# Moving the index and gate copies of an expert loop from ScalarE to GpSimd, and the transpose to the head of VectorE's turn

## The chip, the cores and the metric

The kernel runs on one core of one Trainium2 chip. The metric is the device time of one execution in microseconds (us); the time before is 1584.63 us, the median of three runs (1583.18 to 1586.41).

## The reference, cut to what matters

One decoder layer (1024 tokens, model width 1024): a gated recurrence and a short convolution, an output projection, and then a mixture of 64 small experts, top 8 for each token, beside a shared one. The change touches the routed experts alone. For each of them, in the words of the reference:

```
xb = xt[tok_idx]
yb = swiglu(xb, w_gate_e[e], w_up_e[e], w_down_e[e])
return yb * g[:, None]
...
routed = zeros_like(xt).at[src_tok].add(y_rows)
```

`swiglu` is `(silu(x @ w_gate) * (x @ w_up)) @ w_down`, with weights of 1024x256, 1024x256 and 256x1024 in float32, 3 MB for an expert.

## The kernel before, in words

Two earlier phases end at about 700 us of the profile with a table of work items: 65 in these data, each one expert with up to 160 token slots. For item n the tables in SBUF hold a column of row indices (`K.idx` for slots 0 to 127, `K.quart` for quarter rows, 5 columns an item) and of gate factors (`K.gate[0]` and `K.gate[1]`). `K.XQ[q]` is written by the profile as wi, `K.quart` and the rest as tables.

`phase_experts` runs the items through five engines, each with its own program and in its own order; q is n modulo 2, and nearly all buffers are doubled by q. In its turn n:

- **SyncE** loads the gate and up weights of item n+3 once the gate/up matmuls of item n+1 are done, and the down weights of item n+2 once `low_down(n)` and the rest of item n are done.
- **GpSimd** (POOL) issues `gather(q, n+4)`, five indirect DMAs (`gather_runs`) that fetch the rows of item n+4 into `XQ[q]`, after `turned(n+2)` has emptied that buffer; then `add_rows(n)`: an indirect DMA with add from `YF[q]` (slots 128 to 159) and one from `YE[q]` (slots 0 to 127) into the sum `acc_rows` in HBM. Since two items may add to one row, it waits first until both adds of item n-1 have landed (`s_ad`), and then for the indices (`s_si`) and for ScalarE's results (`s_yk`, `s_ya`).
- **TensorE** does the 64 gate/up matmul passes of item n+1 (L1696), then `down_rest(n)` (L1707, slots 128 to 159) and `down(n)` (L1718 to L1720). `down_rest(n)` waits for `low_down(n)` of VectorE; the gate/up matmuls of item n+2 wait for `turned(n+2)`.
- **ScalarE** (ACT): `high_down(n)` (L1764, WH), `sigmoid(0, n+1)`, `gather_rows(n+4)` (L1752), `sigmoid(1, n+1)`, `add_index(n)` (L1758, L1759), `evict_rest(n)` (L1773, YF) and twice `evict(n)` (L1778, YE). `gather_rows` waits until the gather of item n+2 has landed and copies the five index columns of item n+4 from the tables to `gi[q]`, which the indirect DMAs read. `add_index` waits until the adds of item n-2 have landed and copies two index columns to `si[q]`. The evictions read their scale straight from `K.gate` at column n.
- **VectorE** (DVE): `low_down(n)` (L1837, WL, 128x2048 with both inputs in SBUF), `hidden(0, n+1)`, `turned(n+2)` (L1832, XS: the transpose of the gathered rows), `hidden(1, n+1)`.

In the last three turns `add_index(n)` is given a count that stands for the adds of item n-1. When the last add has landed, SyncE reads the sums back, and a final normalisation writes the output.

Of the kernel before, what the change touches and what calls it, by code (L numbers as in the profile page):

```python
# [12 lines left out]
P = 128  # L13
# [1508 lines left out]
def phase_experts(nc, ins, K, xn2_d, acc_d, out):  # L1522
# [3 lines left out]
    with ExitStack() as ctx:  # L1526
# [19 lines left out]
        si = [(sb(f"sia{i}", [P, 1], I32), sb(f"sib{i}", [P, 1], I32)) for i in two]  # L1546
        quarters_d = xn2_d.rearrange("r (b n) -> (r b) n", b=QUARTERS)
# [9 lines left out]
        s_ad = sem("rows_added")  # L1557
# [12 lines left out]
        turn = {e: sem(f"turn_{e}") for e in ("sp", "pool", "dve", "act")}  # L1570
# [53 lines left out]
        def _(pool):  # L1624
            def gather(q, n):

                pool.wait_ge(s_gi, n - 1)
                pool.sem_inc(turn["pool"], 1)
                pool.wait_ge(s_xk, n - 1)
                pool.sem_inc(turn["pool"], 1)  # L1630
                gather_runs(q, [gi[q][:, s:s + 1] for s in range(RUNS)])
# [6 lines left out]

            def add_rows(n, q):

                if not isinstance(n, int) or n > 0:
                    pool.wait_ge(s_ad, n * 32)
                    pool.sem_inc(turn["pool"], 1)
                pool.wait_ge(s_si, n + 1)
                pool.sem_inc(turn["pool"], 1)
                pool.wait_ge(s_yk, n + 2)
                pool.sem_inc(turn["pool"], 1)
                pool.indirect_dma_start(acc_q, bass.IndirectOffsetOnAxis(ap=si[q][1][:, :], axis=0), YF[q][:, :], None,  # L1648
                                        compute_op=ALU.add,
                                        bounds_check=QUARTERS * T - 1, oob_is_err=False).then_inc(s_ad, 16)  # L1650
                pool.wait_ge(s_ya, n * 2 + 4)
                pool.sem_inc(turn["pool"], 1)
                pool.indirect_dma_start(acc_d, bass.IndirectOffsetOnAxis(ap=si[q][0][:, :], axis=0), YE[q][:, :], None,  # L1653
                                        compute_op=ALU.add,
                                        bounds_check=T - 1, oob_is_err=False).then_inc(s_ad, 16)

            def turn_(i, q, ahead):
                n = i * 2 + q
                if ahead >= 2:
                    gather(q, n + 4)  # L1660
                add_rows(n, q)

            gather_runs(1, [K.quart[:, RUNS + s:RUNS + s + 1] for s in range(RUNS)])
            for q in two:
                gather(q, 2 + q)
# [79 lines left out]
        def _(act):  # L1745
# [3 lines left out]
            def gather_rows(q, n, landed):  # L1749
                act.wait_ge(s_g[q], landed)  # L1750
                act.sem_inc(turn["act"], 1)
                act.activation(gi[q][:, :], K.quart[:, bass.ds(n * RUNS, RUNS)], ACT.Copy).then_inc(s_gi, 1)  # L1752

            def add_index(q, n, added):
                if added is not None:
                    act.wait_ge(s_ad, added)
                    act.sem_inc(turn["act"], 1)
                act.activation(si[q][0][:, :], K.idx[:, bass.ds(n, 1)], ACT.Copy)  # L1758
                act.activation(si[q][1][:, :], K.quart[:, bass.ds(n * RUNS + (RUNS - 1), 1)], ACT.Copy).then_inc(s_si, 1)  # L1759

# [9 lines left out]
            def evict_rest(q, n):  # L1770
                act.wait_ge(s_yr, n + 1)
                act.sem_inc(turn["act"], 1)
                act.activation(YF[q][:, :], yr[:, :], ACT.Copy, scale=K.gate[1][:, bass.ds(n, 1)]).then_inc(s_yk, 1)  # L1773

            def evict(q, n, g):
                act.wait_ge(s_y, n * 2 + (g + 4))
                act.sem_inc(turn["act"], 1)
                act.activation(YE[q][:, 512 * g:512 * g + 512], yp[g][:, :], ACT.Copy, scale=K.gate[0][:, bass.ds(n, 1)]).then_inc(s_ya, 1)  # L1778

            def turn_(i, q, ahead, added):  # L1780
# [3 lines left out]
                if ahead >= 1:  # L1784
                    sigmoid(0, n + 1)
                if ahead >= 3:
                    gather_rows(q, n + 4, i * LANDED + 2 * LANDED)
# [4 lines left out]
                add_index(q, n, added)  # L1792
# [4 lines left out]
            for q in two:  # L1797
                gather_rows(q, 2 + q, LANDED)
# [3 lines left out]
            for q in two:  # L1802
                turn_(0, q, 3, None)
            with act.Fori(0, last - 1) as i:
                for q in two:
                    turn_(i + 1, q, 3, i * 64 + (q + 1) * 32)
            turn_(last, 0, 2, last * 64)
            turn_(last, 1, 1, last * 64 + 32)
            turn_(last + 1, 0, 0, last * 64 + 64)
# [13 lines left out]
        def _(dve):  # L1823
# [26 lines left out]
            def turn_(i, q, ahead):  # L1850
                n, o = i * 2 + q, 1 - q
                low_down(q, n)
                if ahead >= 1:
                    hidden(0, o, n + 1)
                if ahead >= 2:
                    turned(q, n + 2, i * LANDED + 2 * LANDED)
                if ahead >= 1:
                    hidden(1, o, n + 1)
# [65 lines left out]
```

## Time and profile before

| | us |
|---|---|
| time, median of 3 runs | 1584.63 |
| time of the profiled execution | 1584.63 |
| span of the profiled execution, first to last instruction | 1582.8 |
| TensorE busy | 1493.2 (94%) |
| VectorE busy | 917.3 (58%) |
| GpSimd busy | 827.1 (52%) |
| ScalarE busy | 583.5 (37%) |

Busy times are of matmuls, weight loads, vector instructions and, on GpSimd, the writing of the descriptors of indirect DMAs. Waiting, register work and the transfers themselves are not in them. Rows of a timeline give start, duration, engine, line, operation, output<-input, and in brackets the idle time before with what ended it. L1648 with YF is the first instruction of the adds of an item, L1653 with YE the second.

### The profile page before, as it was taken

How to read it: one execution, taken by the hardware profiler on the slowest of the kernel's cores; microseconds unless marked ns; L12 is line 12 of the kernel's file. 1: busy time of each engine (PE TensorE's matmuls, PEld its weight loads, DVE VectorE, ACT ScalarE, POOL GpSimd, SP SyncE). 2: the span in 40 equal slices, each digit the busy share in tenths (PEclk: the TensorE clock that was granted, in tenths of full speed). 3: DMA queues.
4: the chain of work that ended last, by engine and by line, in shares of the span. 5: the costliest groups of instructions: out<-in, count | busy, mean ns of one | idle time of the engine just before them, and what ended most of it. 6: DMA issues, size and time to landing. Idle time of an engine off the chain costs nothing.

```text
span 1582.8 us, 28826 instructions
## 1 busy us (share of the span) xinstructions
PE 1493.2 (94%) x9554; PEld 1275.7 (81%) x9554; DVE 917.3 (58%) x1595; ACT 583.5 (37%) x1052; POOL 827.1 (52%) x697
## 2 busy tenths in 40 slices
PE   6999999999979999978999999999999999999980
PEld 5799989899834675757999988999998889999970
DVE  4333787888867866444555555555555555555542
ACT  6433544544344231102333333343333333333333
POOL 0332154260501323344777777777777777777751
PEclk9999999999989999999999999999999999999985
DMA  5389421121070011436999999999999999999966
GB/s 188 101 265 305 175 81 53 53 78 54 28 296 31 14 54 54 161 124 240 325 339 340 343 336 341 346 342 343 349 341 343 339 340 349 343 344 335 345 188 228
DMA packets 104440, 366.20 MB, mean 231 GB/s; under 512 B 25975, under 2 KB 36120, under 8 KB 83406
## 3 DMA queue, kind: packets, MB, share of 16 engines
q1 hardware_dynamic: 60622, 246.60, 41.3%
q0 software_dynamic: 43776, 119.07, 27.1%
q8 instruction: 23, 0.38, 0.1%
q14 instruction: 19, 0.16, 0.0%
HBM read 300.68 MB, written 73.91 MB: 237 GB/s over the span
## 4 chain that ended last, share of the span: by engine, by line
PE 46%; POOL 3%; issue 3%; DMA 2%; DVE 1%; ACT 0%; POOLq 0%; ACTq 0%; DVEq 0%; SPq 0%; another core or an unknown queue 0%
PE gu L1696 32%; PE ype L1718 4%; PE yrest L1707 4%; PE ype L1720 3%; PE ype L1719 3%; POOL wi L1636 2%; DMA acc_rows<-YE,sia 2%; DVE A L1879 1%; POOL acc_rows L1653 0%; POOL acc_rows L1648 0%; DMA A<-acc_rows 0%; DVE XS L1832 0%; DVE WL L1837 0%; ACT WH L1764 0%; ACT YE L1778 0%
## 5 line engine op out<-in xcount | busy, mean ns | idle before, releaser
L1696 PE MATMUL gu<-XS,place 128*128 128x160 f32 x4160 | 581.4, 300 | 10.6 <-issue 5.5
L1696 PEld LDWEIGHTS gu<-XS,place 128*128 128x128 f32 x4160 | 576.5, 191 | 17.5 <-issue 6.8
L1636 POOL DMA_INDIRECT wi<-xn_rows,gi x320 | 396.3, 1239 | 114.6 <-issue 96.9
L1837 DVE TENSOR_TENSOR WL<-place,WH 128x2048 fp32r<-128x2048 f32 x65 | 149.1, 2294 | 332.8 <-ACT WH L1764 239.7
L1832 DVE STREAM_TRANSPOSE XS<-wi 128x1280 f32<-128x1280 f32 x65 | 165.7, 2549 | 9.3 <-DMA wi<-xn_rows,tables 6.0
L1648 POOL DMA_INDIRECT acc_rows<-YF,sib x65 | 105.3, 1619 | 106.3 <-ACT YF L1773 72.1
L1123 POOL DMA_INDIRECT slot_table<-pay,si x64 | 62.1, 970 | 174.0 <-DVEq L1432 159.4
L1768 ACT ACTIVATE SS<-gu 128x160 f32<-128x160 f32 x130 | 39.4, 303 | 272.8 <-PE gu L1696 228.8
L1764 ACT ACTIVATE WH<-place 128x2048 fp32r<-128x2048 f32 x65 | 124.2, 1911 | 0.5 <-issue 0.5
L1653 POOL DMA_INDIRECT acc_rows<-YE,sia x65 | 103.8, 1597 | 21.7 <-issue 19.7
L1718 PE MATMUL ype<-WH,hidh 128*128 128x512 f32 x260 | 109.2, 420 | 0.0
L1720 PE MATMUL ype<-WH,hidr 128*128 128x512 f32 x260 | 102.6, 395 | 0.0
L1719 PE MATMUL ype<-WL,hidh 128*128 128x512 f32 x260 | 102.5, 394 | 0.0
L1778 ACT ACTIVATE YE<-ype,tables 128x512 f32<-128x512 f32 x130 | 83.4, 684 | 29.9 <-PE ype L1720 17.8
L1758 ACT ACTIVATE sia<-tables 128x1 int32 (+1 forms) x65 | 13.2, 203 | 183.1 <-DMA acc_rows<-YE,sia 151.1
L1718 PEld LDWEIGHTS ype<-WH,hidh 128*128 128x128 f32 x260 | 49.3, 189 | 35.5 <-issue 26.7
L1707 PE MATMUL yrest<-place,HF 128*32 128x256 f32 x1040 | 70.4, 389 | 6.4 <-DVE WL L1837 6.4
L1161 PE MATMUL op<-wo,place 128*128 128x512 f32 x128 | 61.4, 625 | 8.6 <-DVE place L1370 5.9
L367 PE MATMUL bank<-xT_high,wf_parts 128*128 128x384 f32 (+2 forms) x192 | 67.2, 350 | 0.0
L368 PE MATMUL bank<-xT_low,wf_parts 128*128 128x384 f32 (+2 forms) x192 | 64.9, 338 | 0.0
L369 PE MATMUL bank<-xT_high,wf_parts 128*128 128x384 f32 (+2 forms) x192 | 64.6, 337 | 0.0
L465 PEld LDWEIGHTS sc<-wi 128*128 128x128 f32 x448 | 56.1, 191 | 8.4 <-issue 5.7
(297 smaller groups left out, 2519.9 us busy)
## 6 DMA issues: line engine op xcount, KB each, us to landing
place<-in_w_gate_e SPq DMA_DIRECT2D x65, 1024.0 KB
place<-in_w_up_e SPq DMA_DIRECT2D x65, 1024.0 KB
place<-in_w_down_e SPq DMA_DIRECT2D x65, 1024.0 KB
place<-in_w_in POOLq DMA_DIRECT2D x16, 512.0 KB, 7.0
late_parts<-wq_parts POOLq DMA_DIRECT2D x8, 1024.0 KB, 6.0
late_parts<-xn_parts POOLq DMA_DIRECT2D x8, 1024.0 KB, 5.9
wf_parts<-late_parts POOLq DMA_DIRECT2D x8, 1024.0 KB, 5.1
w_low<-late_parts POOLq DMA_DIRECT2D x8, 1024.0 KB, 5.2
```

Source lines behind the costliest of these rows:

```text
L1636: pool.indirect_dma_start(XQ[q][:, s * DQ:(s + 1) * DQ], None, quarters_d, bass.IndirectOffsetOnAxis(ap=index[s], axis=0)).then_inc(s_g[q] ...
L1648: pool.indirect_dma_start(acc_q, bass.IndirectOffsetOnAxis(ap=si[q][1][:, :], axis=0), YF[q][:, :], None, compute_op=ALU.add, bounds_check ...
L1653: pool.indirect_dma_start(acc_d, bass.IndirectOffsetOnAxis(ap=si[q][0][:, :], axis=0), YE[q][:, :], None, compute_op=ALU.add, bounds_check ...
L1696: last = pe.matmul(gu[f][:, k, :], raw[:, t, f * P:f * P + P], XS[:, q, t, :], start=(t == 0), stop=(t == KT - 1))
L1707: last = pe.matmul(yr[j * CAP1:(j + 1) * CAP1, :], HF[q][:, f, P:CAP], raw[:, f, j * DQ:(j + 1) * DQ], start=(f == 0), stop=(f == 1), tile ...
L1718: pe.matmul(yp[g][:, :], hh, high[:, f, cols], start=(f == 0), stop=False)
L1719: pe.matmul(yp[g][:, :], hh, low[:, f, cols], start=False, stop=False)
L1720: last = pe.matmul(yp[g][:, :], hl, high[:, f, cols], start=False, stop=(f == 1))
L1764: act.activation(WH[q][:, :], WR[q][2][:, :], ACT.Copy).then_inc(s_dhi, 1)
L1778: act.activation(YE[q][:, 512 * g:512 * g + 512], yp[g][:, :], ACT.Copy, scale=K.gate[0][:, bass.ds(n, 1)]).then_inc(s_ya, 1)
L1832: nc.vector.transpose(XS[:, q, :, :].rearrange("p t (s j) -> p s t j", s=RUNS), XQ[q].rearrange("p (s i t) -> p s t i", s=RUNS, t=KT)).the ...
L1837: tt(WL[q][:, :], WR[q][2][:, :], WH[q][:, :].bitcast(F32), ALU.subtract).then_inc(s_dlo, 1)
```

## The change

GpSimd makes its own copies of the indices: `gi[q]` in `gather`, `si[q]` in `add_rows`, each followed by a wait for the copy. It also copies the two gate columns of the next item to new tiles `gt`, from which ScalarE's evictions now take their scale. ScalarE loses `gather_rows` and `add_index`; its evictions wait for the gates (`s_gt`) and for a count `s_free` that GpSimd raises once the adds of the item before have landed. The wait for the landed gather moves to GpSimd. On VectorE, `turned(n+2)` moves from between the two `hidden` to the head of the turn, before `low_down(n)`.

```
@@ -1624,9 +1625,8 @@
             def gather(q, n):
 
+                pool.tensor_copy(gi[q][:, :], K.quart[:, bass.ds(n * RUNS, RUNS)]).then_inc(s_gi, 1)
                 pool.wait_ge(s_gi, n - 1)
-                pool.sem_inc(turn["pool"], 1)
-                pool.wait_ge(s_xk, n - 1)
                 pool.sem_inc(turn["pool"], 1)
                 gather_runs(q, [gi[q][:, s:s + 1] for s in range(RUNS)])
@@ -1636,12 +1636,19 @@
+            def gates(n, q):
+                for r in two:
+                    last = pool.tensor_copy(gt[q][r][:, :], K.gate[r][:, bass.ds(n, 1)])
+                last.then_inc(s_gt, 1)
+
             def add_rows(n, q):
 
+                pool.tensor_copy(si[q][0][:, :], K.idx[:, bass.ds(n, 1)]).then_inc(s_si, 1)
+                pool.tensor_copy(si[q][1][:, :], K.quart[:, bass.ds(n * RUNS + (RUNS - 1), 1)]).then_inc(s_si, 1)
                 if not isinstance(n, int) or n > 0:
                     pool.wait_ge(s_ad, n * 32)
-                    pool.sem_inc(turn["pool"], 1)
-                pool.wait_ge(s_si, n + 1)
+                    pool.sem_inc(s_free, 1)
+                pool.wait_ge(s_si, n * 2 + 2)
                 pool.sem_inc(turn["pool"], 1)
                 pool.wait_ge(s_yk, n + 2)
@@ -1656,12 +1663,22 @@
             def turn_(i, q, ahead):
                 n = i * 2 + q
+                if ahead >= 1:
+                    gates(n + 1, 1 - q)
                 if ahead >= 2:
+                    pool.wait_ge(s_g[q], i * LANDED + 2 * LANDED)
+                    pool.sem_inc(turn["pool"], 1)
+                    pool.wait_ge(s_xk, n + 3)
+                    pool.sem_inc(turn["pool"], 1)
                     gather(q, n + 4)
                 add_rows(n, q)
 
+            pool.sem_inc(s_free, 2)
             gather_runs(1, [K.quart[:, RUNS + s:RUNS + s + 1] for s in range(RUNS)])
+            gates(0, 0)
             for q in two:
+                pool.wait_ge(s_g[q], LANDED)
+                pool.wait_ge(s_xk, q + 1)
                 gather(q, 2 + q)
@@ -1768,45 +1773,37 @@
             def evict_rest(q, n):
+                act.wait_ge(s_gt, n + 1)
+                act.wait_ge(s_free, n + 1)
                 act.wait_ge(s_yr, n + 1)
-                act.sem_inc(turn["act"], 1)
-                act.activation(YF[q][:, :], yr[:, :], ACT.Copy, scale=K.gate[1][:, bass.ds(n, 1)]).then_inc(s_yk, 1)
+                act.activation(YF[q][:, :], yr[:, :], ACT.Copy, scale=gt[q][1][:, 0:1]).then_inc(s_yk, 1)
...
-                if ahead >= 3:
-                    gather_rows(q, n + 4, i * LANDED + 2 * LANDED)
...
-                add_index(q, n, added)
                 evict_rest(q, n)
@@ -1849,12 +1846,11 @@
             def turn_(i, q, ahead):
                 n, o = i * 2 + q, 1 - q
+                if ahead >= 2:
+                    turned(q, n + 2, i * LANDED + 2 * LANDED)
                 low_down(q, n)
                 if ahead >= 1:
                     hidden(0, o, n + 1)
-                if ahead >= 2:
-                    turned(q, n + 2, i * LANDED + 2 * LANDED)
-                if ahead >= 1:
                     hidden(1, o, n + 1)
```

## Rows read from the trace of the kernel before

**Rows 1.** Windows: stretch, its length, busy us of PE, PEld, DVE, ACT, POOL, clock, DMA share, GB/s

```profile
1390.00:1490.00 100.00, 100.00 (x730) 89.98 (x729) 54.30 (x80) 36.49 (x72) 73.56 (x55) 1.00 1.01 340
1490.00:1540.00 50.00, 43.56 (x311) 37.92 (x311) 23.58 (x36) 15.53 (x30) 29.96 (x22) 0.92 0.80 245
```

**Rows 2.** Groups by line and form, 760 to 1540 us: busy, mean ns, idle before

```profile
L1636 POOL DMA_INDIRECT wi<-xn_rows,gi x300 | 375.3, 1251 | 91.4 <-issue 91.4
...
L1758 ACT ACTIVATE sia<-tables 128x1 int32 x61 | 12.4, 203 | 176.1 <-DMA acc_rows<-YE,sia 144.1 <-issue 32.0
```

**Rows 3.** Timeline, one steady turn (n = 15), from 914 to 937 us

```profile
914.14 8.85 PE L1696 MATMUL gu<-XS,place 128*128 128x160 f32 x64
915.20 1.62 POOL L1648 DMA_INDIRECT acc_rows<-YF,sib  x1 [0.85 <-ACT YF L1773]
917.13 1.59 POOL L1653 DMA_INDIRECT acc_rows<-YE,sia  x1 [0.30 <-issue]
919.03 1.01 POOL L1636 DMA_INDIRECT wi<-xn_rows,gi  x1 [0.30 <-issue]
919.96 2.29 DVE L1837 TENSOR_TENSOR WL<-place,WH 128x2048 fp32r<-128x2048 f32 x1 [6.42 <-ACT WH L1764]
920.34 2.76 POOL L1636 DMA_INDIRECT wi<-xn_rows,gi  x1 [0.30 <-issue]
923.52 2.66 DVE L1832 STREAM_TRANSPOSE XS<-wi 128x1280 f32<-128x1280 f32 x1
...
925.92 0.95 POOL L1636 DMA_INDIRECT wi<-xn_rows,gi  x1 [0.30 <-issue]
...
926.78 8.85 PE L1696 MATMUL gu<-XS,place 128*128 128x160 f32 x64
...
927.96 1.63 POOL L1648 DMA_INDIRECT acc_rows<-YF,sib  x1 [1.10 <-ACT YF L1773]
...
933.86 0.21 ACT L1752 ACTIVATE gi<-tables 128x5 int32 x1 [2.23 <-DMA wi<-xn_rows,gi]
935.57 1.07 PE L1707 MATMUL yrest<-place,HF 128*32 128x256 f32 x16
```

**Rows 4.** GpSimd's sequencer, line of the count after the wait for landed adds

```profile
L1643 POOLq EVENT_SEMAPHORE  x1: 17/17/17, 926.8 to 926.8; - x1
```

**Rows 5.** Timeline, first turns of the stage (GpSimd and VectorE)

```profile
724.90 0.29 DVE L1848 TENSOR_TENSOR hidr<-HF,hidh 128x128 fp32r<-128x128 f32 x1
...
730.39 2.50 DVE L1832 STREAM_TRANSPOSE XS<-wi 128x1280 f32<-128x1280 f32 x1
...
733.70 0.94 POOL L1636 DMA_INDIRECT wi<-xn_rows,gi  x1 [13.04 <-DVE XS L1832]
...
739.94 1.63 POOL L1648 DMA_INDIRECT acc_rows<-YF,sib  x1 [0.30 <-issue]
```

**Rows 6.** Timeline of GpSimd, the first adds of items 2 and 7

```profile
771.34 1.62 POOL L1648 DMA_INDIRECT acc_rows<-YF,sib  x1 [2.96 <-issue]
...
837.96 1.62 POOL L1648 DMA_INDIRECT acc_rows<-YF,sib  x1 [1.28 <-issue]
```

**Rows 7.** Timeline, last turns of the stage

```profile
1521.63 1.62 POOL L1648 DMA_INDIRECT acc_rows<-YF,sib  x1 [1.40 <-issue]
...
1529.92 0.20 ACT L1758 ACTIVATE sia<-tables 128x1 int32 x1 [12.43 <-DMA acc_rows<-YE,sia]
...
1533.42 1.56 POOL L1653 DMA_INDIRECT acc_rows<-YE,sia  x1 [0.30 <-issue]
...
1539.63 0.20 ACT L1758 ACTIVATE sia<-tables 128x1 int32 x1 [3.78 <-DMA acc_rows<-YE,sia]
...
1552.70 1.56 POOL L1648 DMA_INDIRECT acc_rows<-YF,sib  x1 [6.36 <-ACT YF L1773]
```

**Rows 8.** Timeline of GpSimd: its smallest instructions

```profile
438.93 0.13 POOL L1109 IOTA rowc<- 128x1 f32 x1
439.00 0.19 POOL L1110 IOTA e<- 128x64 f32 x1
```

More of the change, by code:

```diff
@@ L1546, in phase_experts @@
         si = [(sb(f"sia{i}", [P, 1], I32), sb(f"sib{i}", [P, 1], I32)) for i in two]
+        gt = [(sb(f"gta{i}", [P, 1]), sb(f"gtb{i}", [P, 1])) for i in two]
         quarters_d = xn2_d.rearrange("r (b n) -> (r b) n", b=QUARTERS)
@@ L1556, in phase_experts @@
         s_g = K.s_g
-        s_ad = sem("rows_added")
+        s_gt, s_ad, s_free = sem("gates_set"), sem("rows_added"), sem("rows_free")
         s_xk = sem("x_turned")
@@ L1569, in phase_experts @@
         outv = out.rearrange("b (j p) n -> p (b j) n", p=P)
-        turn = {e: sem(f"turn_{e}") for e in ("sp", "pool", "dve", "act")}
+        turn = {e: sem(f"turn_{e}") for e in ("sp", "pool", "dve")}
         block = ctx.enter_context(nc.Block())
@@ L1747, in _ @@
             act.sem_inc(s_yk, 1)
-            def gather_rows(q, n, landed):
-                act.wait_ge(s_g[q], landed)
-                act.sem_inc(turn["act"], 1)
[L1752 to L1759, printed above, removed]
             def high_down(q, n, loads):
@@ L1770, in evict_rest, with turn_ @@
             def evict_rest(q, n):
+                act.wait_ge(s_gt, n + 1)
+                act.wait_ge(s_free, n + 1)
                 act.wait_ge(s_yr, n + 1)
-                act.sem_inc(turn["act"], 1)
-                act.activation(YF[q][:, :], yr[:, :], ACT.Copy, scale=K.gate[1][:, bass.ds(n, 1)]).then_inc(s_yk, 1)
+                act.activation(YF[q][:, :], yr[:, :], ACT.Copy, scale=gt[q][1][:, 0:1]).then_inc(s_yk, 1)
             def evict(q, n, g):
                 act.wait_ge(s_y, n * 2 + (g + 4))
-                act.sem_inc(turn["act"], 1)
-                act.activation(YE[q][:, 512 * g:512 * g + 512], yp[g][:, :], ACT.Copy, scale=K.gate[0][:, bass.ds(n, 1)]).then_inc(s_ya, 1)
-            def turn_(i, q, ahead, added):
+                act.activation(YE[q][:, 512 * g:512 * g + 512], yp[g][:, :], ACT.Copy, scale=gt[q][0][:, 0:1]).then_inc(s_ya, 1)
+            def turn_(i, q, ahead):
                 n = i * 2 + q
@@ L1795, in turn_ @@
                     evict(q, n, g)
-            for q in two:
-                gather_rows(q, 2 + q, LANDED)
             sigmoid(0, 0)
@@ L1801, in _ @@
             last = pairs(act)
-            for q in two:
-                turn_(0, q, 3, None)
-            with act.Fori(0, last - 1) as i:
+            with act.Fori(0, last) as i:
                 for q in two:
[L1806 to L1809, printed above, removed]
+                    turn_(i, q, 2)
+            turn_(last, 0, 2)
+            turn_(last, 1, 1)
+            turn_(last + 1, 0, 0)
             act.activation(rt[:, 0:1], K.eps[:, 0:1], ACT.Sqrt).then_inc(s_r, 1)
@@ L1854, in turn_ @@
                     hidden(0, o, n + 1)
-                if ahead >= 2:
-                    turned(q, n + 2, i * LANDED + 2 * LANDED)
-                if ahead >= 1:
                     hidden(1, o, n + 1)
```

## The prediction

> **What bounds the kernel now.** I read the windows first. From about 740 us on, TensorE is busy for the whole of every stretch, at a granted clock of 1.00 (the 2.4 GHz level), until the last turns, where 50 us hold 43.56 busy; the DMA share is 1.01 [rows 1]. In the timeline the gate/up matmuls start at 914.14 and 926.78: a turn takes 12.64 us, and TensorE sets it [rows 3]. ScalarE is busy for 36 of 100 us [rows 1], so what it gives up buys nothing by its length.
>
> Then I read what stands just behind TensorE. GpSimd's cycle, from one YF add to the next, is 12.76 us in the same turn (915.20 to 927.96) [rows 3]. The reader is to see three things in it. Its chain is a circle: an add of item n waits until the adds of item n-1 have landed, the add issued until 918.72 landed at 926.8, 8.1 us later [rows 4], and the next began at 927.96. Inside that wait five gathers are issued (919.03 to 926.87), so GpSimd has only about 1 us between the end of its issuing and the next add. And one gather of five takes 2.76 us in place of 0.95: it overlaps WL (919.96 to 922.25) and ends 0.85 us after it [rows 3]. Over 300 gathers the mean is 1251 ns [rows 2], so this costs 5 x (1.25 - 0.95) = 1.5 us a turn.
>
> Last, the slack toward TensorE. The transpose XS ends at 926.18, and the gate/up matmuls that need it start at 926.78 [rows 3]: 0.6 us. A slower GpSimd has nearly nothing to eat there.
>
> **The change part by part.** *ScalarE* loses three copies of 0.2 us [rows 2] and its waits for landed transfers. Its evictions now wait for `s_free`, which GpSimd raises on the same landing that ScalarE waited for. In mid-stage that is worth nothing, since TensorE's rest matmuls need only the eviction of the item before. I cost it at nothing; the cover is those 12.64 us, and if it were gone a late eviction would cost its own lateness.
>
> *VectorE* does XS before WL. Today the gather whose issuing ends at 926.87 is seen landed at 933.86, that is 7.0 us later, and the rest matmuls of that turn run at 935.57 [rows 3]. With the new order XS (2.5) and WL (2.3) both lie between: 933.86 + 4.8 = 938.7, so 3.1 us too late. It is paid once, not each turn: TensorE slips until GpSimd is 3.1 us less behind, and then both go at the slower one's pace. But it removes the last slack, so that GpSimd's cycle becomes TensorE's. Further, if GpSimd is no more than that far behind, its adds meet the weight loads at another time. In the ramp of the old kernel, when it was less far behind, its cycle was (837.96 - 771.34)/5 = 13.3 us [rows 6], so a cycle above 12.64 needs no copies at all there.
>
> *GpSimd* gets five copies and two waits for its own copies. No row shows a copy on GpSimd. The nearest are its 128x1 fills, which start 0.07 us after one another [rows 8], and ScalarE's copy of the same column, 0.20 us [rows 2]. I take 0.10, nearer the fill since it is the same engine: 0.5 for five, bounds 0.35 and 1.0. By the Trainium skill (Perfetto Trace Analysis, GPSIMD Engine Instruction) a GpSimd instruction is to be timed by the spacing of starts and not by its reported duration; by the durations in the rows (0.13 and 0.19) the five would be 0.65 to 0.95.
>
> The dearer part is what the waits do. Issued in a row, the indirect DMAs stand 0.30 apart [rows 3]. After a wait, the first begins later: XS ended at 732.89 and the gather began at 733.70, 0.8 us [rows 5]; the count after the landed add stands at 926.8 and the add began at 927.96, 1.1 us through three waits [rows 3, 4]. In the new order the wait for `gi` can only pass when the copy has run, and the copy stands behind the YE add in GpSimd's own line; the wait for `si` stands behind the fifth gather in the same way. So there is one break of 0.8 ahead of the gathers and one of 0.9 ahead of the adds, and neither lies under the landing of the adds any more.
>
> The new cycle by issue alone: adds 1.62 + 0.30 + 1.59 = 3.51; copies 0.5; break 0.8; gathers 5 x 0.95 + 4 x 0.30 = 5.95; hold by WL 1.5; break 0.9. Sum 13.16 us. By landing it is 3.51 + 8.1 + 1.1 = 12.7, so issue is now the longer. Bounds: with the hold falling into a break, copies at 0.35 and a second break of 0.3 it is 11.0, so that landing decides (12.7 to 12.8); with copies at 1.0 it is 13.7.
>
> The hold is kept, since with XS first WL runs after a landing that comes some 7 us after the fifth gather, and a cycle later that is again amid the gathers.
>
> On the hold the Trainium skill (SBUF — State Buffer, Who interferes with whom) says that a VectorE instruction with two SBUF inputs contends with a GpSimd instruction that reads SBUF, and that whichever starts second is blocked altogether. By that rule the new copies, which read SBUF, can be held as well. The trace agrees with it for the gather: 2.76 us beside WL, 0.95 elsewhere [rows 3].
>
> *The start.* XS of item 2 now follows `hidden(1, 0)` (ends 725.19) instead of standing behind WL: it ends at 727.7, not 732.89 [rows 5]. With the copy and the break the gathers start at 728.6; WL (727.7 to 730.0) holds the first until 730.9, the other four take 5.0, copies and break 1.1: first add at 737.0 in place of 739.94, a head start of 2.9.
>
> *The tail.* In the last turns ScalarE waits for the adds of the item just before (12.43 us at 1529.92, which stops TensorE too), and each next add waits for ScalarE: from the YF add at 1521.63 to the last at 1552.70 it is 31.07 for three cycles [rows 7]. Now only the adds are chained: 1.56 + 0.30 + 1.56 = 3.4 of issue, 4.65 of landing (1534.98 to 1539.63) and a break of 0.9 make 9.0, three times 27.0. Gain 4.
>
> **The sum.** From the last YF add to the end of the span it is 1582.8 - 1552.7 = 30.1. Before: 739.94 + 61 cycles of 12.815 (to 1521.63) + 31.07 + 30.1 = 1582.8. After: 737.0 + 61 x 13.16 + 27.0 + 30.1 = 1596.9. The profiled execution's time is 1.8 over its span and is itself the median of the runs, so 1598.7, put at 1599. The break-even cycle is 12.93: within 0.2% (3.2 us, about what a measurement of this kernel can tell from no change) lie cycles from 12.88 to 12.98.
>
> **The rivals.**
> - *Faster: the landing of the adds still sets GpSimd's cycle.* If WL mostly falls into the new breaks, issue is under 12.7, and the cycle stays at the old mean of 12.815. Then 737.0 + 781.7 + 57.1 + 1.8 = 1578. It is decided below 12.88. For it: the two breaks are new room into which WL can fall. Against: TensorE's slack goes, and the old ramp ran at 13.3 [rows 6]. Its floor is TensorE: the gate/up matmuls of item 64 start at 926.78 + 47 x 12.64 = 1520.9; 8.85, twice 3.8 and the eviction (1.4) lead to 1538.8, where the YE add now stands at 1554.6, so 1569.
> - *The breaks and copies cost more.* Copies held behind WL or at 0.2 us each: cycle 13.6 to 13.7, 1625 to 1631.
> - *No difference:* cycle 12.88 to 12.98, where the start and tail pay for the cycle.
> - *It doesn't remove what it seems to:* ScalarE's waits were off the path, save at the tail. That is in all cases.
>
> **How the numbers follow.** Forecast, slower by issue at a cycle of 12.98 to 13.55: 0.50, time 1599 (1588 to 1622). Dearer breaks, over 1622: 0.14. No difference: 0.09. Faster: 0.27, of which 0.05 under 1571. The range 1571 to 1624 leaves out some 0.18; cases of both signs hold much, and the likeliest one's own range stands above. Slower 0.64, same 0.09, faster 0.27.
>
> **What would show it.** The spacing of YF adds about 13.2 in mid-stage; the first gather of a turn over 1 us after the YE add's end, and the YF add over 1 us after the last gather's; TensorE in windows of 100 us busy only about 96, its turn 13.2, stalled ahead of L1707 by WL; one gather in five still near 2.5 us; the first YF add near 737; the last three cycles at 9.0; ScalarE idle more and never first in a chain. I am wrong if issuing overlaps the waits after all (breaks of 0.3), or if the landing shrinks as GpSimd slows and holds move out of the gathers.

## The result and the profile after

| | before | after |
|---|---|---|
| time, median of 4 runs each, taken together | 1585.52 | 1637.58 (1635.55 to 1638.66) |
| ratio to before | | 1.0326, 95% interval 1.0305 to 1.0348 |
| span of the profiled execution | 1582.8 | 1638.8 |

The change makes the kernel 3.3% slower, against a forecast of 0.9%, and the time is above the range. The sign and the engine that sets the time came out as forecast; the size did not, and neither did the step that VectorE's new order is paid for once. All ratios below are of runs in the chip's faster state; one run of the kernel without the gate copies took 5394 us and is in no ratio.

Windows of the kernel after (columns as in [rows 1]), of two stretches in mid-stage, with the sum of six from 890 to 1490 us:

```profile
1090.00:1190.00 100.00, 91.49 (x672) 81.62 (x671) 51.14 (x76) 30.13 (x43) 75.36 (x88) 1.00 0.97 317
1190.00:1290.00 100.00, 94.06 (x676) 84.32 (x673) 48.98 (x75) 32.94 (x46) 75.35 (x88) 1.00 0.94 318
...
sum 600.00, PE 554.82 PEld 497.12 DVE 297.13 ACT 185.39 POOL 451.30; mean PE 92.47 PEld 82.85 DVE 49.52 ACT 30.90 POOL 75.22
```

TensorE, busy for all of such a stretch before [rows 1], now misses 7.5 us of 100 on the mean of the six, at a granted clock of 1.00 (0.98 in two of them). What it misses stands in the groups by line of 760 to 1590 us (columns as in [rows 2]):

```profile
L1636 POOL DMA_INDIRECT wi<-xn_rows,gi x297 | 383.1, 1290 | 123.0 <-issue 71.9 <-POOL gi L1628 48.3 <-DMA acc_rows<-YE,sia 2.7
...
L1655 POOL DMA_INDIRECT acc_rows<-YF,sib x61 | 99.1, 1624 | 65.9 <-issue 26.7 <-POOL sib L1647 23.5 <-ACT YF L1779 8.7
...
L1724 PE MATMUL yrest<-place,HF 128*32 128x256 f32 x976 | 68.2, 398 | 54.7 <-DVE WL L1834 54.7
L1641 POOL COPY gta<-tables 128x1 f32 x60 | 47.7, 795 | 0.0
```

TensorE waits 54.7 us for WL, ahead of the rest matmuls. WL stands behind XS, and XS waits for gathered rows, so this is GpSimd's lateness passed on. GpSimd itself waits 48.3 us for its own copy of `gi` and 23.5 us for its own copy of `sib`: these are the two new waits, 0.82 and 0.39 us a turn in this account, which puts each wait down to what ended last.

One turn in the timeline of the kernel after, the answer to [rows 3], and below it GpSimd's adds in the last turns, the answer to [rows 7]:

```profile
1001.02 1.62 POOL L1655 DMA_INDIRECT acc_rows<-YF,sib  x1 [0.98 <-POOL sib L1647]
1002.95 1.58 POOL L1660 DMA_INDIRECT acc_rows<-YE,sia  x1 [0.30 <-issue]
1003.96 0.76 POOL L1641 COPY gta<-tables 128x1 f32 x1
1004.08 0.75 POOL L1641 COPY gtb<-tables 128x1 f32 x1
1004.20 0.76 POOL L1628 COPY gi<-tables 128x5 int32 x1
1005.78 1.02 POOL L1636 DMA_INDIRECT wi<-xn_rows,gi  x1 [0.83 <-POOL gi L1628]
...
1006.94 2.50 DVE L1829 STREAM_TRANSPOSE XS<-wi 128x1280 f32<-128x1280 f32 x1 [8.04 <-DMA wi<-xn_rows,gi]
1009.36 2.25 DVE L1834 TENSOR_TENSOR WL<-place,WH 128x2048 fp32r<-128x2048 f32 x1
...
1009.64 2.78 POOL L1636 DMA_INDIRECT wi<-xn_rows,gi  x1 [0.30 <-issue]
...
1011.85 1.93 PE L1724 MATMUL yrest<-place,HF 128*32 128x256 f32 x16 [2.58 <-DVE WL L1834]
...
1012.73 0.98 POOL L1636 DMA_INDIRECT wi<-xn_rows,gi  x1 [0.31 <-issue]
1013.72 0.20 POOL L1646 COPY sia<-tables 128x1 int32 x1
1013.86 0.17 POOL L1647 COPY sib<-tables 128x1 int32 x1
1015.09 1.62 POOL L1655 DMA_INDIRECT acc_rows<-YF,sib  x1 [1.05 <-ACT YF L1779]
...
1578.84 1.62 POOL L1655 DMA_INDIRECT acc_rows<-YF,sib  x1 [0.98 <-ACT YE L1783]
...
1588.19 1.58 POOL L1655 DMA_INDIRECT acc_rows<-YF,sib  x1 [3.59 <-issue]
1590.08 3.39 POOL L1660 DMA_INDIRECT acc_rows<-YE,sia  x1 [0.30 <-issue]
...
1599.13 1.57 POOL L1655 DMA_INDIRECT acc_rows<-YF,sib  x1 [5.13 <-ACT YE L1783]
...
1608.36 1.57 POOL L1655 DMA_INDIRECT acc_rows<-YF,sib  x1 [5.49 <-issue]
```

The turn takes 14.07 us here. From the end of the YE add (1004.53) to the first gather it is 1.25 us; the fourth gather meets WL and takes 2.78 in place of 0.95; from the end of the last gather (1013.71) to the next YF add it is 1.38, of which 1.05 stand behind the last copy. XS and WL stand back to back, and the rest matmuls start 0.24 us after WL, stopped for 2.58 us.

**The account.** The first YF add moved from 739.94 to 736.31 (-3.6); 61 cycles took 842.5 us (to 1578.84) in place of 781.7 (+60.8); the last three took 29.5 in place of 31.1 (-1.6); from the last YF add to the end it is 30.4 in place of 30.1 (+0.3). The sum is 56, the difference of the two spans.

The tables below split GpSimd's cycle, by the rows of GpSimd's timeline, into four parts that add up to it. *Adds*: start of the YF add to end of the YE add. *Gap*: from there to the first gather. *Gathers*: to the end of the fifth. *To add*: from there to the next YF add. *Distance* is how far the YF add of an item starts behind TensorE's rest matmuls of that item. Means from item 12 to item 59:

| kernel | cycle | adds | gap | gathers | to add | distance |
|---|---|---|---|---|---|---|
| before | 12.62 | 3.52 | 0.30 | 7.46 | 1.34 | 16.8 |
| after, predicted | 13.16 | 3.51 | 1.1 | 7.45 | 1.1 | |
| after | 13.75 | 3.51 | 1.29 | 7.60 | 1.34 | 17.9 |

### The profile page after: what moved, and what is told of

Read it like the earlier page. It is cut to its first block, busy times and chain, and to the rows that moved or that the text cites. A ratio compares the mean times of both kernels' runs of the same rounds, so it can differ in the third digit from the quotient of the medians.

```text
span 1638.8 us, 28709 instructions
## 1 busy us (share of the span) xinstructions
PE 1498.1 (91%) x9554; PEld 1276.1 (78%) x9554; DVE 909.0 (55%) x1595; ACT 562.4 (34%) x858; POOL 891.6 (54%) x1021
## 4 chain that ended last, share of the span: by engine, by line
POOL 25%; issue 18%; DMA 10%; POOLq 2%; PE 1%; DVE 1%; ACT 0%; DVEq 0%; ACTq 0%; SPq 0%
POOL wi L1636 16%; DMA acc_rows<-YE,sia 9%; POOL acc_rows L1660 4%; POOL acc_rows L1655 2%; POOL sia L1646 1%; POOL gta L1641 1%; DVE A L1875 1%; PE gu L1713 1%; DMA wi<-xn_rows,gi 1%; POOL sib L1647 0%; POOL gi L1628 0%; POOL gtb L1641 0%; POOLq L1628 0%; DMA A<-acc_rows 0%; POOLq L1687 0%
## 5 line engine op out<-in xcount | busy, mean ns | idle before, releaser
L1636 POOL DMA_INDIRECT wi<-xn_rows,gi x320 | 408.1, 1275 | 132.5 <-issue 77.4
L1783 ACT ACTIVATE YE<-ype,gta 128x512 f32<-128x512 f32 x130 | 89.4, 689 | 102.6 <-PE ype L1737 102.1
L1724 PEld LDWEIGHTS yrest<-place,HF 128*32 128x32 f32 x1040 | 28.3, 111 | 80.9 <-issue 70.5
L1779 ACT ACTIVATE YF<-yrest,gtb 128x256 f32<-128x256 f32 x65 | 31.0, 476 | 127.1 <-PE yrest L1724 83.8
```

The source lines that it names most:

```text
L1636: pool.indirect_dma_start(XQ[q][:, s * DQ:(s + 1) * DQ], None, quarters_d, bass.IndirectOffsetOnAxis(ap=index[s], axis=0)).then_inc(s_g[q] ...
L1724: last = pe.matmul(yr[j * CAP1:(j + 1) * CAP1, :], HF[q][:, f, P:CAP], raw[:, f, j * DQ:(j + 1) * DQ], start=(f == 0), stop=(f == 1), tile ...
```

## The experiments

Theory A is the prediction's: GpSimd's own issuing (copies, the two waits right behind them, a gather held by WL) is the longest thing in the turn. The rival B was that VectorE's order does it, through the landing of the gathers; C, that WL's hold on GpSimd does it.

### The order put back

The kernel after, with `turned(n+2)` again between the two `hidden`.

```
-                if ahead >= 2:
-                    turned(q, n + 2, i * LANDED + 2 * LANDED)
                 low_down(q, n)
                 if ahead >= 1:
                     hidden(0, o, n + 1)
+                if ahead >= 2:
+                    turned(q, n + 2, i * LANDED + 2 * LANDED)
+                if ahead >= 1:
                     hidden(1, o, n + 1)
```

> The changed kernel with VectorE's order of before (the transpose between the two hidden steps); all copies and waits on GpSimd stay. Theory A (GpSimd's own issuing with its two breaks sets the cycle: 3.51 adds + 1.29 to the first gather + 7.61 gathers + 1.34 to the next add = 13.76 us): cycle 13.6 to 13.8, time 1622 to 1638, at most one slip of some us less. Rival B (with the transpose first the slack toward TensorE is gone and the landing at small distance sets the cycle): cycle under 13.1, time under 1600.

Measured: ratio 1.0335 (1.0307 to 1.0364), cycle 13.81. Putting the order back gives nothing back, as A has it and B does not. But the parts are others: adds 4.15, gap 1.76, gathers 6.12, to add 1.78, distance 22.6. Three rows of its timeline:

```profile
1259.97 1.83 POOL L1641 COPY gta<-tables 128x1 f32 x1
...
1262.88 1.07 POOL L1636 DMA_INDIRECT wi<-xn_rows,gi  x1 [0.83 <-POOL gi L1628]
...
1271.11 1.62 POOL L1655 DMA_INDIRECT acc_rows<-YF,sib  x1 [1.82 <-ACT YE L1783]
```

The five gathers are free of WL here, and a copy or an add is held instead. The hold moves and does not go. In 14 of the 47 turns the next add also comes more than 1.45 us after the last gather (up to 5.33), so at this distance issuing alone is not the whole account.

### The order alone

The kernel before, with only VectorE's turn in the new order (the same lines the other way round).

> The kernel before with the transpose at the head of VectorE's turn, nothing else. Theory A: the cycle stays with the landing of the adds, 12.6 to 12.8, time 1585 to 1595 (one slip of some 3 us). Rival B: the cycle is 13.3 as in the ramp of the kernel before, time about 1620.

Measured: ratio 1.0049 (1.0023 to 1.0076), the ten runs from 1585.11 to 1601.94 us. I had 12.6 to 12.8 for the cycle and got two stretches: items 8 to 28 at 12.78 and a distance of 6.1, then, after one turn of 17 us, items 31 to 59 at 13.08 and a distance of 16.0. So the order by itself costs 0.5%, and not only once. (Three of the ten runs took 1585 to 1587 us and seven 1594 to 1602; the profiled one is of the seven.) In the slow stretch WL ends 0.24 us ahead of the rest matmuls in many turns, as in the kernel after.

### Both index copies moved ahead of their waits

The kernel after, but `gi` of the next item is copied behind the gathers of this turn, and `sia`, `sib` are copied ahead of the gathers. All five copies remain; no wait stands right behind its copy. (`next_index` and `add_index` hold the copy lines of the kernel after, the first with the wait for the landed gather.)

```
-                pool.tensor_copy(gi[q][:, :], K.quart[...]).then_inc(s_gi, 1)
...
+                add_index(n, q)
                 if ahead >= 2:
-                    pool.wait_ge(s_g[q], i * LANDED + 2 * LANDED)
...
                     pool.wait_ge(s_xk, n + 3)
...
                     gather(q, n + 4)
+                    next_index(1 - q, n + 5, i * LANDED + (2 + q) * LANDED)
```

> The changed kernel with the same five copies on GpSimd a stage earlier: the copy to gi is issued behind the gathers of the turn before, the two to si ahead of the gathers, so that no wait for a copy stands right behind it. Theory A (the breaks, not the copies, are the price): to the first gather 0.5 to 0.7, to the add the rest of the landing, cycle 12.6 to 12.9, time 1575 to 1595. Rival B (order of VectorE): cycle stays at 13.3 or more, time over 1610. Rival C (the copies themselves are dear, at their reported 0.8 us): cycle over 13.3 too, with the gap to the first gather still over 1.0.

Measured: ratio 1.0166 (1.0138 to 1.0193), half of the loss gone with the same work on GpSimd. That is less than A had (cycle 12.6 to 12.9, time to 1595): the cycle is 13.35 and the time 1612.55 us, which B's numbers fit. So this run alone does not tell the two apart; the next one shows that both have a part. Items 31 to 59 go at 13.10, with a gap of 0.69. Before that, items 8 to 28 go at 13.40 with a distance of 6.4, where a copy meets WL. Three rows of its timeline:

```profile
1098.95 2.29 DVE L1842 TENSOR_TENSOR WL<-place,WH 128x2048 fp32r<-128x2048 f32 x1 [5.03 <-issue]
...
1099.01 2.27 POOL L1649 COPY gta<-tables 128x1 f32 x1
1101.23 0.18 POOL L1649 COPY gtb<-tables 128x1 f32 x1
```

A copy of 128x1 that starts 0.06 us after WL lasts as long as WL, 2.27 us. The Trainium skill (SBUF — State Buffer, Who interferes with whom) has it that whichever of the two starts first keeps the shared ports for its whole length, and the other is blocked. For a copy that starts second the trace agrees: 2.27 us, and 0.18 for the copy that follows WL. WL itself is never held in these runs: uncut it takes 2.23 to 2.38 us in all of them, also where it starts inside a running add (at 1016.53, shown below).

### Copies ahead, and the order put back

Both edits above in one kernel.

> The changed kernel with the copies a stage earlier and VectorE's order of before. Theory A: cycle as in the kernel before, 12.6 to 12.7, tail shorter by some 4 us, first add earlier by 0 to 5 us: time 1576 to 1588. Rival B of the run with the copies ahead (there the order capped the distance at 16.5 us and the landing took 13.1 at that distance): here the cap is gone and the cycle falls from 13.15 to 12.6. If it stays at 13.1, the order was not what held it.

Measured: ratio 1.0032 (1.0015 to 1.0049), cycle 12.89: adds 3.52, gap 1.23, gathers 7.07, to add 1.06, distance 16.7. I had 12.6 to 12.7. With the waits out of the way the order does matter: 13.35 on the whole with it new, 12.89 with it old. Putting it back alone did nothing; that fits a cycle that is the longer of two things, of which the waits were the longer, but no run shows it in this form.

### The gate copies left out

The kernel after, where ScalarE's evictions read `K.gate` directly again.

```
-                    last = pool.tensor_copy(gt[q][r][:, :], K.gate[r][:, bass.ds(n, 1)])
-                last.then_inc(s_gt, 1)
+                pool.sem_inc(s_gt, 1)
...
-                act.activation(YF[q][:, :], yr[:, :], ACT.Copy, scale=gt[q][1][:, 0:1])
+                act.activation(YF[q][:, :], yr[:, :], ACT.Copy, scale=K.gate[1][:, bass.ds(n, 1)])
```

> The changed kernel without the two gate copies; the evictions read their scale from the table as before. Theory A: the two cost their spacing, 0.1 us each, so cycle 13.5 to 13.65, time 1624 to 1634. Rival C (they cost their reported 0.79 us each): cycle 12.6 to 12.8, time under 1600.

Measured: ratio 1.0267 (1.0237 to 1.0297), cycle 13.54, gap 1.06 in place of 1.29. Two copies that meet no WL cost 0.23 us a turn, 0.12 each, which is also the spacing of their starts (1003.96, 1004.08), and not the 0.76 us that each is shown to last. This bears out the rule of the Trainium skill that the prediction leaned on (Perfetto Trace Analysis, GPSIMD Engine Instruction).

### Three copies, no wait behind them

The kernel with the copies ahead and the order put back, its two gate copies left out as well.

> The kernel of the changed version with the index copies moved ahead (the gather indices behind the gathers of the turn before, the add indices ahead of the gathers), VectorE in the order of before, and now without the two gate copies: GpSimd runs three copies a turn and no wait stands right behind a copy it needs. Theory A (issue sets the cycle while it is the longer, the landing of the adds at 12.7 to 12.8 below that; each gate copy costs 0.1, and can be held by the low-part subtraction): cycle 12.7 to 12.85 against 12.89 with the gate copies, ratio 0.997 to 1.002; the gap ahead of the first gather 0.45 to 0.5 when nothing is held. Rival (the held copy, not the copies' count, keeps the cycle at 12.9: another copy is then held in its place): cycle 12.9 again, ratio 1.003, with a gap of over 2 us ahead of the gathers in many turns.

Measured: ratio 1.0028 (1.0011 to 1.0044), cycle 12.89, the same as with five copies. Here the rival was right: the gap is 0.47 in the turns where nothing is held and 1.6 to 2.5 in the others, since the copy of `sia` now stands where that of `gta` stood and is held in its place. So what the copies cost depends more on whether one of them meets WL than on how many there are.

### Spare copies in the kernel before

Five copies into unused tiles at the places of the new ones, once with a wait right behind each group, once with only a wait, ahead of the first copy, for the copies of the turn before.

```
+                    for k in two:
+                        pool.tensor_copy(dm[k][:, 0:1], K.idx[:, bass.ds(n + 1, 1)])
+                    pool.tensor_copy(dm[2 + q][:, :], K.quart[...]).then_inc(s_dm, 1)
+                    pool.wait_ge(s_dm, n * 2 + 1)
...
                     gather(q, n + 4)
+                    pool.tensor_copy(dm[4][:, 0:1], K.idx[:, bass.ds(n, 1)])
+                    pool.tensor_copy(dm[5][:, 0:1], K.idx[:, bass.ds(n, 1)]).then_inc(s_dm, 1)
+                    pool.wait_ge(s_dm, n * 2 + 2)
...
                 add_rows(n, q)
```

> The kernel before with five spare copies on GpSimd (three ahead of the gathers, two behind them) into tiles that nobody reads, each group followed by a wait for its copy; ScalarE's own copies and waits and VectorE's order stay as before. Theory A (the breaks set the cycle by themselves): gap from the last add to the first gather 1.3 us, from the last gather to the next add 1.3, cycle 13.6 to 13.8, time 1625 to 1640. Rival B (the moved waits between the engines and VectorE's order are needed): cycle under 13.2, time under 1605.

> The same five spare copies on GpSimd, with no wait for them right behind. Theory A: gap to the first gather 0.5 to 0.7, the landing of the adds still sets the cycle, 12.6 to 12.75, time 1584 to 1592. Rival C (the copies themselves are the price): cycle over 13.2.

Measured: with the waits 1.0631 (1.0601 to 1.0661) and a cycle of 14.43; without, 1.0092 (1.0074 to 1.0111) and 12.96. The waits make most of it, which is A. Both lie above A's numbers. Without the waits I had 12.6 to 12.75 and a gap of 0.5 to 0.7; the gap is 1.31, since in about half of the turns WL holds a copy (up to 2.92 us). With them the parts are adds 4.21, gap 2.13, gathers 6.08 and to add 2.00, and 14.43 is more than the change itself gives in either order (13.75, 13.81). ScalarE's copies still wait for landings there as before; whether that is the rest was not separated. This run says which of the two is dear, and not how dear in the kernel after.

### WL cut short

The kernel after, `low_down` over 64 of its 2048 columns; the low part of the other columns is zero and left out of the result.

```
-                tt(WL[q][:, :], WR[q][2][:, :], WH[q][:, :].bitcast(F32), ALU.subtract)
+                tt(WL[q][:, 0:64], WR[q][2][:, 0:64], WH[q][:, 0:64].bitcast(F32), ALU.subtract)
```

> The changed kernel with low_down cut from 2048 to 64 columns (WL is zeroed once; the small correction that the rest of it carries is left out of the result). Theory A with the hold as a term: the held gather goes from some 2.6 us back to 0.95 to 1.0, the gathers of a turn take 6.0 to 6.1 in place of 7.61, cycle 12.1 by issue, so that the landing decides: 12.6 to 12.9, time 1580 to 1600. Rival D (the long gather has another cause, as room in the queue): gathers stay at 7.6, cycle 13.7.

Measured: ratio 0.9904 (0.9884 to 0.9924), cycle 12.72: adds 3.85, gap 1.31, gathers 6.08, to add 1.47. The group of the gathers in this run:

```profile
L1636 POOL DMA_INDIRECT wi<-xn_rows,gi x296 | 287.6, 972 | 122.6 <-issue 71.9 <-POOL gi L1628 48.3 <-DMA acc_rows<-YE,sia 2.4
```

972 ns in place of 1290: WL's hold is 5 x 0.32 = 1.6 us of a turn. The gap keeps its 1.31 and the wait for `gi` its 48.3 us, and TensorE is busy for 399.51 of 400 us (1000 to 1400). The cut also takes 2 us from VectorE's turn, which this run does not separate from the hold. So C names a real term, larger than the 1.13 us a turn that the change adds, but it was there before too (gathers 7.46), and it is the breaks that were added.

### One wait at a time

To see which of the two waits matters, each was taken off its copy alone, first in the old order of VectorE, then in the new. "Scatter" means that `sia` and `sib` are copied ahead of the gathers, "gather" that `gi` is copied behind those of the turn before; each is the half of the edit shown above.

> The changed version with VectorE in the order of before and only the two add-index copies moved ahead of the gathers: of the two waits that stand right behind their copies, the one ahead of the gathers stays, the one ahead of the adds is gone. The anchors are this order with both waits (cycle 13.81) and with neither (12.89). Theory A (each break costs its own time, about 1 us, and the cycle is the longer of issue and landing): gap from the last gather to the YF add 0.35 when the adds have landed, cycle 12.9 to 13.2, ratio 1.003 to 1.014. Rival (GpSimd is slowed by the copies as such, wherever they stand): cycle 13.6 to 13.8, ratio 1.028 or more.

> The same with only the gather-index copy moved, behind the gathers of the turn before: the wait ahead of the gathers no longer stands behind its copy, the one ahead of the adds does. Theory A: gap from the YE add to the first gather 0.6 to 0.7 when nothing is held, gap to the YF add about 1.3, cycle 13.0 to 13.3, ratio 1.006 to 1.018, so that the sum of what the two moves save, each against 13.81, is more than the 0.92 that both save together (the landing cuts the second saving off). Rival (only one of the two breaks matters): one of these two runs is at 13.8 and the other at 12.9.

> The changed version, its VectorE order kept, with only the gather-index copy moved behind the gathers of the turn before: GpSimd is that of the run in the old order which reached a cycle of 12.65, and only VectorE's order differs from it. Theory A with the order as a second bound (with the transpose ahead of the low part the gathers must have landed earlier, so GpSimd can be only some 16 to 18 us behind TensorE, and two kernels at that bound went at 13.14): cycle 13.1 to 13.2, ratio 1.010 to 1.019. Rival (the order costs nothing once the copy and its wait no longer stand ahead of the gathers): cycle 12.65, ratio 0.996 to 0.999.

> The changed version, its order kept, with only the add-index copies moved ahead of the gathers: the wait ahead of the gathers stays. Theory A (this wait and the hold are what is dear, the other wait only adds its own gap where the adds have landed already): gap ahead of the first gather 1.5, ahead of the YF add 0.3 to 0.9, cycle 13.15 to 13.4, ratio 1.010 to 1.022. Rival (the wait behind the gathers alone makes 13.76): cycle 12.9 to 13.15, ratio below 1.008.

Measured (in the new order the stretch in which the distance has settled is split too):

| kernel | ratio, 95% | cycle, 12 to 59 | adds | gap | gathers | to add | distance |
|---|---|---|---|---|---|---|---|
| old order, both waits | 1.0335 | 13.81 | 4.15 | 1.76 | 6.12 | 1.78 | 22.6 |
| old, scatter ahead | 1.0106 (1.0086 to 1.0125) | 13.15 | 3.58 | 1.91 | 7.06 | 0.60 | 17.8 |
| old, gather ahead | 0.9965 (0.9952 to 0.9977) | 12.65 | 3.51 | 1.61 | 6.08 | 1.45 | 19.7 |
| old, both ahead | 1.0032 | 12.89 | 3.52 | 1.23 | 7.07 | 1.06 | 16.7 |
| new order, both waits | 1.0326 | 13.75 | 3.51 | 1.29 | 7.60 | 1.34 | 17.9 |
| new, scatter ahead | 1.0128 (1.0088 to 1.0168) | 13.45 | | | | | |
| the same, items 22 to 59 | | 13.38 | 3.53 | 1.50 | 7.65 | 0.71 | 15.9 |
| new, gather ahead | 1.0057 (1.0038 to 1.0075) | 13.11 | | | | | |
| the same, items 8 to 28 | | 12.71 | 3.52 | 1.67 | 6.07 | 1.45 | 7.4 |
| the same, items 34 to 59 | | 13.06 | 3.51 | 0.48 | 7.50 | 1.57 | 16.6 |
| new, both ahead, items 31 to 59 | 1.0166 | 13.10 | 3.52 | 0.69 | 7.55 | 1.34 | 16.0 |

With the order old, each wait taken off alone gives 0.66 or 1.16 us back; the expectation only asked for more than 0.92 together, and a rival in which one wait alone matters is out. With it new, `gi` alone gives the expected cycle (13.1 to 13.2), but a ratio under the 1.010 I had. The third row is **faster than both kernels**, by 0.35% of the one before: 1580.71 us (1577.99 to 1581.88) beside 1586.34. I had 13.0 to 13.3 for it, and it is back at TensorE's own 12.64. ScalarE's new waits (`s_gt`, `s_free`) stand in this kernel as in the kernel after, so they are not what costs there. One window and one turn of this kernel:

```profile
1090.00:1190.00 100.00, 100.00 (x730) 90.00 (x729) 57.20 (x80) 31.66 (x47) 79.28 (x96) 1.00 1.03 344
```

```profile
1016.03 1.58 POOL L1664 DMA_INDIRECT acc_rows<-YE,sia  x1 [0.30 <-issue]
1016.53 2.29 DVE L1839 TENSOR_TENSOR WL<-place,WH 128x2048 fp32r<-128x2048 f32 x1 [4.71 <-ACT WH L1774]
1017.04 1.82 POOL L1645 COPY gta<-tables 128x1 f32 x1
1018.81 0.18 POOL L1645 COPY gtb<-tables 128x1 f32 x1
1019.14 1.03 POOL L1635 DMA_INDIRECT wi<-xn_rows,gi  x1 [0.15 <-issue]
...
1024.29 0.95 POOL L1635 DMA_INDIRECT wi<-xn_rows,gi  x1 [0.30 <-issue]
1025.25 0.20 POOL L1641 COPY gi<-tables 128x5 int32 x1
1025.38 0.18 POOL L1650 COPY sia<-tables 128x1 int32 x1
1025.50 0.17 POOL L1651 COPY sib<-tables 128x1 int32 x1
1026.72 1.62 POOL L1659 DMA_INDIRECT acc_rows<-YF,sib  x1 [1.05 <-issue]
```

GpSimd is busier than in the kernel after (79.28 of 100 for 75.36) and TensorE misses nothing. The first gather begins 0.15 us after the copy ahead of it, in place of 0.83. WL starts 0.5 us after the YE add did, so it finds that add already running and holds the copy of `gta` behind it: the gap is 1.61 in place of the 0.47 of the turns without a hold, so the hold costs 1.14 us here, against 7.5 - 6.08 = 1.4 where it falls on the gathers. Its start and end keep what the prediction gave the change: first YF add at 736.97, last three cycles 27.9.

The same GpSimd program under the new order has a turn in either place. From its timeline, at 1060 us (distance 7.4) and at 1238 us (16):

```profile
1060.56 2.20 POOL L1645 COPY gta<-tables 128x1 f32 x1
...
1236.65 0.75 POOL L1645 COPY gta<-tables 128x1 f32 x1
...
1238.33 2.50 DVE L1834 STREAM_TRANSPOSE XS<-wi 128x1280 f32<-128x1280 f32 x1 [5.70 <-DMA wi<-xn_rows,gi]
1240.75 2.25 DVE L1839 TENSOR_TENSOR WL<-place,WH 128x2048 fp32r<-128x2048 f32 x1
1241.55 2.27 POOL L1635 DMA_INDIRECT wi<-xn_rows,gi  x1 [0.30 <-issue]
```

and between them the turn of item 28, which carries it from the one to the other; the last row is the landing of its YE add in the chain of waits, counted from the start of the add's issue:

```profile
1095.78 0.69 ACT L1788 ACTIVATE YE<-ype,gta 128x512 f32<-128x512 f32 x1 [2.22 <-remote]
...
1098.30 2.29 DVE L1839 TENSOR_TENSOR WL<-place,WH 128x2048 fp32r<-128x2048 f32 x1 [4.91 <-ACT WH L1774]
1098.64 3.39 POOL L1664 DMA_INDIRECT acc_rows<-YE,sia  x1 [0.95 <-issue]
...
1098.64 13.13 DMA acc_rows<-YE,sia
```

At 7.4 the hold is on the copy, and the cycle is 12.71. In this turn ScalarE's second YE eviction starts after 2.22 us of idle time (the rows do not show why), so the YE add begins 0.34 us after WL and not before it. WL holds it, 3.39 us in place of 1.58, and it lands 9.7 us after its end (13.13 - 3.39) in place of 8.1 [rows 4]. The turn takes 16.8 us. GpSimd is pushed back and settles at 16.6. There WL follows XS at once, in the midst of the next gathers, and the cycle is 13.06. I take 16.6 for the farthest that this order allows, since XS must now be over 2.3 us (WL) earlier; no run shows that. In the old order the distance grows to 19.7, where the hold is on the copy again.

The other two kernels of this order with two stretches change over at item 28 as well, with the YE add held in the same way, 0.34 us behind the start of WL: 3.40 us at 1101.38 with the order alone, 3.39 us at 1113.20 with both copies ahead. A held add is not enough by itself, as six in the kernel with the order alone, from 882 to 1061 us, passed without it; why it is item 28 each time is open.

### The tail

The kernel before, where the last three items copy their add indices after the adds of two items before, not of the one just before.

```
+            prev = act.value_load(K.prev[0:1, 0:1], min_val=E_N // 2 - 2, max_val=LIMIT - 2)
-            turn_(last, 0, 2, last * 64)
-            turn_(last, 1, 1, last * 64 + 32)
-            turn_(last + 1, 0, 0, last * 64 + 64)
+            turn_(last, 0, 2, prev * 64 + 32)
+            turn_(last, 1, 1, last * 64)
+            turn_(last + 1, 0, 0, last * 64 + 32)
```

> The kernel before with one change at the end: in the last three turns ScalarE copies an item's add indices once the adds of the item two before it have landed, not those of the item just before (the buffers alternate, so that is enough). The main loop is untouched. Theory A (the chained waits of ScalarE and GpSimd are what makes the last three cycles 31.07 us, and what stops TensorE for 6.4 us at 1529.7): main cycle 12.6 in mid-stage as before, the last three cycles 27.5 to 29.5, last gate/up to rest matmuls without the stop, span some 2 to 3.5 us shorter, ratio 0.998 to 0.9985. Rival (the tail is set by the landing of the adds and the low-part subtraction alone): last three cycles still 31, ratio 1.000 within 0.001.

Measured: ratio 0.9992 (0.9982 to 1.0002). The last three cycles are 27.9 us in place of 31.1 (8.98, 10.04 and 8.90), as expected, and the rest matmuls of item 63 follow those of item 62 by 12.64 us, without the stop. The span is not shorter (1584.7), where I had it 2 to 3.5 us shorter: this execution reached item 61 at 1526.25, 4.6 us later than the one of the kernel before, by a later start (742.38) and some short stops of TensorE. So the 3 us of the tail are shown, and their worth in the whole time is not: the interval holds 0.2% as well as nothing.

## Why the prediction missed, point by point

- **Which engine would set the time: right.** TensorE loses its 100 of 100, its rest matmuls wait for WL alone, and the cycle is that of GpSimd's issuing. Moving copies, with the work unchanged, moves the cycle from 13.81 to 12.65.
- **The copies, 0.5 for five: right in size.** 0.12 each by the spacing and by the run without the gate copies, so 0.6. The drain behind the last one is more than I gave: the break ahead of the gathers was costed as 0.3 + 0.8 and is 1.29. Its 0.8 is the trace's 0.83; the rest stands in the time until the last copy is shown done, 0.42 us after the YE add.
- **The break ahead of the adds, 0.2 + 0.9: the first term that was mis-sized.** It is 1.34. The rows gave 1.16 (926.8 to 927.96) for the way through three waits [rows 3, 4]; I shaved it to 0.9, though no wait of the three was gone. The timeline shows 0.98 or 1.05 from the end of the last copy, and the two copies take 0.3 ahead of it.
- **The gathers with the hold, 5.95 + 1.5: mis-sized by 0.15, and not in the hold.** They take 7.60, not 7.45. Free of WL they take 6.08 (the kernel with `gi` ahead in the old order), so the hold is 1.52; the first gather behind a break takes 1.02, not 0.95.
- Together these are 0.19 + 0.24 + 0.15, so 0.6 us a turn. The first twelve turns are longer still (13.99, with 7.76 in the gathers), so the mean of all 61 cycles is 13.81 in place of 13.16, and 61 x 0.65 = 40 us of the 42 by which the span was missed. Nothing else was large: the tail took 29.5 for 27.0, where one YE add was held for 3.39 us, and the first add came at 736.3 for 737.0. That last number is luck in part: the gathers were to start at 728.6 with the first of them held, and they started at 727.33 unheld, while WL held the copy of `sia` for 1.87 us (733.30).
- **The rival of the dearer breaks** came nearest, with a cycle of 13.6 to 13.7, and its upper end, 1631, lies outside the range I gave. But it got there by copies held behind WL or at 0.2 us each, and from 850 to 1500 us no copy is held and each costs 0.12; the breaks themselves were dearer. Two terms stood under rows of this case (0.9 for 1.16, and 0.95 for a first gather of 1.01), so the error leaned one way, and it comes 61 times.
- **VectorE's order, "paid once": wrong as a step, without effect on this time.** The order by itself gives 13.08 in its far stretch, and with the copy of `gi` ahead it makes 13.06 out of 12.65. It is paid in each turn; the rows of the two stretches put that down to where the hold falls. It did not add to 13.75: with the order put back the time is the same.
- **ScalarE's lost copies at nothing: right,** as far as the kernel at 12.65 shows, which has lost them too. Its waits at the tail are worth 3 us, where I gave 4; in the kernel after the held add left 1.6 of them.
- **Left open.** In the old order one wait removed (12.65) is better than both (12.89), and the other one removed only gives 13.15. The parts show that the hold sits on the copy in the first and mostly on gathers in the other two; why these settle at a distance of 17 to 18 and not at 19.7 no run tells. Nor was it tried to keep WL clear of GpSimd altogether.

## What to carry to other kernels

A tiny copy on an engine that issues transfers costs 0.1 us; a wait for it right behind it costs most of a microsecond (0.83 us idle here, 0.15 where the wait is for a copy of the turn before). Put the copy a stage earlier in the program, with other issues between it and its wait. When a sum of small terms is multiplied by the trip count, take each at its full row, and before calling a shift in time "paid once", ask what it moves onto what in the turn after.

## What the runs showed of the hardware that I had not expected

- A GpSimd copy of 128x1 in SBUF can last 2.27 us, when it starts just after a VectorE instruction with two SBUF inputs; an indirect add of 1.6 us is stretched to 3.4 in the same way (1590.08).
- Copies queued behind an add are shown with 0.75 us though their starts are 0.12 us apart; the same copies behind gathers are shown with 0.2.
- VectorE's WL is not stretched by the GpSimd instructions that it stretches: it takes at most 2.38 us in every profiled run, beside adds and gathers that are already running too.
- One program goes at 12.71 or 13.06 us a turn, by how far two engines are apart, and the change came in one turn, where an add began 0.34 us behind WL and took 3.39 us. With the order alone, runs of the same kernel lie from 1585 to 1602 us.
